# Four plain gate/up tiles more per feed-forward block, two Strassen units fewer, and new orders at the seams

**Profile.** The page is one execution under the profiler, slowest core; times in us unless marked ns, Lnnn a source line. Parts: engine busy times, 40 slices in busy tenths (PEclk is TensorE's granted clock), DMA queues, the critical chain, the costliest instruction groups (busy, mean ns, idle before and its releaser), DMA issues.

```text
span 2793.5 us, 57247 instructions
## 1 busy us (share of the span) xinstructions
PE 2671.8 (96%) x17722; PEld 2610.1 (93%) x17722; DVE 1781.4 (64%) x2655; ACT 1107.2 (40%) x2009; POOL 961.4 (34%) x783
## 2 busy tenths in 40 slices
PE   7899999999999889999979999999999997999998
PEld 7899999889999789999979999998899997999997
DVE  5988823575444798882478887255644458888725
ACT  4444523333332544452344444132333344444413
POOL 3655502140001465550246553031300034655312
PEclk8999999999999999999989999999999998999998
DMA  3223223122223123223213232232122221322322
GB/s 102 73 81 87 80 84 84 54 76 67 74 73 91 31 76 90 77 78 89 82 29 90 86 90 79 75 89 72 48 75 75 77 77 31 91 78 87 89 71 89
DMA packets 435455, 212.80 MB, mean 76 GB/s; under 512 B 45017, under 2 KB 433595, under 8 KB 435259
## 3 DMA queue, kind: packets, MB, share of 16 engines
q1 hardware_dynamic: 431652, 207.27, 25.8%
q10 hardware_dynamic: 3638, 3.51, 0.4%
HBM read 207.21 MB, written 5.29 MB: 76 GB/s over the span
## 4 chain that ended last, share of the span: by engine, by line
PE 79%; DVE 11%; issue 6%; ACT 2%; DVEq 1%; POOL 1%; DMA 0%; ACTq 0%; SPq 0%; POOLq 0%
PE ps L704 10%; PE ps L705 10%; PE ps L706 10%; PE ps L645 9%; PE ps L647 8%; PE ps L646 8%; PE ps L794 6%; PE ps L795 6%; PE ps L796 6%; PE ps L691 4%; DVE mid_lo L1846 2%; DVE h L1636 2%; DVE x_r L1618 2%; PE ps L841 1%; DVE w_lo L1600 1%
## 5 line engine op out<-in xcount | busy, mean ns | idle before, releaser
L704 PE MATMUL ps<-x_r,w_hi 128*128 128x320 f32 x1920 | 600.2, 313 | 28.9 <-DVE x_r L1687 17.0
L2256 POOL TENSOR_TENSOR w_lo<-raw,w_hi 128x512 fp32r<-128x512 f32 x320 | 457.0, 1439 | 474.6 <-ACT w_hi L1063 472.9
L706 PE MATMUL ps<-x_r,w_lo 128*128 128x320 f32 x1920 | 596.5, 311 | 0.0
L1600 DVE TENSOR_TENSOR w_lo<-raw,w_hi 128x1024 fp32r<-128x1024 f32 (+1 forms) x224 | 279.9, 1256 | 341.6 <-ACT w_hi L1071 341.4
L705 PE MATMUL ps<-x_r,w_hi 128*128 128x320 f32 x1600 | 496.5, 310 | 0.0
L794 PE MATMUL ps<-mid_hi,w_hi 128*128 128x320 f32 x1408 | 440.5, 313 | 10.6 <-DVE mid_lo L1846 10.5
L796 PE MATMUL ps<-mid_hi,w_lo 128*128 128x320 f32 x1408 | 437.8, 311 | 0.0
L795 PE MATMUL ps<-mid_lo,w_hi 128*128 128x320 f32 x1408 | 437.7, 311 | 0.0
L2212 POOL TENSOR_TENSOR acc_y<-acc_y,sq 128x320 f32<-128x320 f32 x96 | 94.3, 982 | 989.4 <-ACT sq L1081 987.6
L1071 ACT ACTIVATE w_hi<-raw 128x1024 fp32r<-128x1024 f32 (+1 forms) x232 | 236.4, 1026 | 458.3 <-PE ps L796 294.9
L704 PEld LDWEIGHTS ps<-x_r,w_hi 128*128 128x128 f32 x1920 | 363.4, 189 | 36.7 <-DVE x_r L1687 19.4
(11 more groups left out here) (213 smaller groups left out, 4969.6 us busy)
## 6 DMA issues: line engine op xcount, KB each, us to landing
raw<-in_ffn_w_gate_dram SPq DMA_DIRECT2D x360, 128.0 KB, 2.3
raw<-in_ffn_w_up_dram SPq DMA_DIRECT2D x360, 128.0 KB, 2.3
raw<-in_ffn_w_down_dram SPq DMA_DIRECT2D x348, 128.0 KB, 2.2
raw<-in_w_in_dram SPq DMA_DIRECT2D x304, 128.0 KB, 2.3
raw<-in_w_branch_dram SPq DMA_DIRECT2D x64, 128.0 KB, 2.7
raw<-in_w_out_dram SPq DMA_DIRECT2D x64, 128.0 KB, 2.2
raw<-in_ffn_w_down_dram SPq DMA_DIRECT2D x68, 64.0 KB, 1.9
rows<-in_x_prompt_dram SPq DMA_DIRECT2D x4, 512.0 KB, 5.6
```

The lines of the kernel that those rows point to most:

```text
L704: pe.matmul(bank(b), wh, lhs(0, k), start=begin and k == 0, stop=False, skip_group_check=True)
L706: mm = pe.matmul(bank(b), wl, lhs(0, k), start=False, stop=k == QK - 1, skip_group_check=True)
L1600: dve.tensor_tensor(w_cols(1, hi_slot, 0, nk), raw_cols(raw_slot, 0, nk), f32(w_cols(0, hi_slot, 0, nk)), ALU.subtract).then_inc(w_split, 1)
L2256: pool.tensor_tensor(w_cols(1, slot, k0, k0 + QK), src, f32(w_cols(0, slot, k0, k0 + QK)), ALU.subtract).then_inc(ws_lo, 1)
```

**Starting point.**

| | us |
|---|---|
| median of 3 runs | 2794.66 (2794.41 to 2794.68) |
| the profiled execution | 2795.28 |
| its span in the trace | 2793.5 |
| PE busy | 2671.8 (96%) |
| DVE, ACT, POOL busy | 1781.4, 1107.2, 961.4 |
| TensorE clock granted, mean | 0.974 of full speed |

**Computes.**

```python
h = h + 0.5 * rmsnorm(swiglu(rmsnorm(h, g[0]), f1g, f1u, f1d), g[1])   # FFN 1, hidden width 2816
h = h + rmsnorm(mixer(rmsnorm(h, g[2])), g[3])                         # pool, attention, conv, gates
h = h + 0.5 * rmsnorm(swiglu(rmsnorm(h, g[4]), f2g, f2u, f2d), g[5])   # FFN 2
# swiglu(x) = (silu(x @ w_gate) * (x @ w_up)) @ w_down
```

**Patch.**

- `PLAIN = 4`: the hidden tiles 0 to 3 are plain. Four more weight tiles (gate and up of hidden tiles 2 and 3) go through a new function `extra_four` on PE, 192 matmuls of 320 columns, between `first_four` and the units; they use the same slots 0 to 3, so ACT splits them (`extra_high`) when the last group of `first_four` on that slot is done, and DVE makes their low parts (`extra_low`). `UNITS` is 18, the loop has eight rounds.
- `first_four` computes half 1 by x tile: for each of the eight x tiles three weight tiles, high and low, then the fourth weight tile, then the pass with the low x. Banks of half 1 are 0, 4, 6 and 7. This holds for the mixer too.
- DVE scales half 0's results (`scale_first(0)`) before the low parts of half 1's x, not after; the four `difference`s move from POOL to DVE; the x sums and their splits are made beside the extra tiles. ACT's order follows.
- The four products silu(gate)*up of half 0 and half 1 of the plain tiles (`head_mid`), now eight, go one into each round of the loop.
- All low parts of half 1's hidden tiles are made by DVE. Six, not two, low parts of half 0 come before `last_quarters` of the last unit, and `first_quarters` after it comes before the tiles 13 to 21.
- In the seams the low parts of half 0's x, the last weight splits and the inverse for x come before `new_h` of half 1, which is one run of eight tiles. In the mixer one group comes before the transposes.

```diff
-UNITS = NF - 2
+PLAIN = 4
+UNITS = NF - PLAIN
+        FIRST_BANKS = ((0, 1, 2, 3), (0, 4, 6, 7))
+        EXTRA_BANKS = (1, 2, 3, 5, 4, 6, 7, 1)
...
+                low_of_x(0)
+                pe.wait_ge(inv_x_made, 2 * n + 1)
+                for k in range(KD):
+                    pe.wait_ge(x_hi_made, 16 * n + 8 + k + 1)
+                    for s in range(1, 4):
+                        for w_part in range(2):
+                            one(1, w_part, 0, s, k, w_part == 0 and k == 0)
+                pe.wait_ge(evac, g + 4 + 1)
+                for k in range(KD):
+                    for w_part in range(2):
+                        one(1, w_part, 0, 0, k, w_part == 0 and k == 0)
+                low_of_x(1)
+
+            def extra_four(w0, g, n):
+                free = [g + 6, g + 7, g + 8, None, g + 10, g + 11, g + 12, g + 13]
+                for s in range(4):
+                    pe.wait_ge(w_split, w0 + HEAD_T + s + 1)
+                    for hf in range(2):
+                        j = 2 * s + hf
...
+                        for k in range(KD):
+                            for w_part, x_part in ((0, 0), (0, 1), (1, 0)):
+                                mm = pe.matmul(bank(EXTRA_BANKS[j]), w_tile(w_part, s, k), x_op(x_part, k, hf),
...
+                first_half(sm - 1)
...
+                scale_first(0)
+                x_lows(sm - 1, l, 4 * n)
                 inverse(sm - 1, 3)
+                for k in range(QK):
+                    difference(k)
+                extra_low(0)
+                for k in range(QK):
+                    sums12(k)
+                second_half(sm - 1)
+                scale_first(1)
+                extra_low(1)
+                for k in range(QK):
+                    sums12_low(k)
+                scale_extra(0)
+                extra_low(2)
                 w0_low(0, 0)
...
                 with dve.Fori(0, UNITS // 2 - 1) as i:
+                    head_mid(i)
                     body(1, i * 2 + 1, i)
                     body(2, i * 2 + 2, i + 1)
...
-                for k in range(7, 9):
+                for k in range(7, 13):
                     mid_low(k, 0)
                 last_quarters(u, u, i)
-                for k in range(9, 13):
+                chunk_low(2)
+                first_quarters(u + 1, u + 1, i + 1, only12=True)
+                for k in range(13, NF):
                     mid_low(k, 0)
-                for k in range(1, 13, 2):
+                for k in range(14):
                     mid_low(k, 1)
```

More of the change, by code:

```diff
@@ L521, in unit @@
                         load(2 * (u % 2) + j, columns(w_ffn[n][u % 2], l, 0, KD, i * (2 * P) + j * P, 2 * (u % 2) + j), free[j])
-                unit(0, 1, [(w_split, w0 + 1), (w_split, w0 + 2)])
-                unit(1, 1, [(w_split, w0 + 3), (w_split, w0 + 4)])
+                for s in range(HEAD_T):
+                    load(s, columns(w_ffn[n][s % 2], l, 0, KD, (2 + s // 2) * P, s), (w_split, w0 + s + 1))
+                for u in range(2):
+                    unit(u, PLAIN // 2, [(w_split, w0 + HEAD_T + 2 * u + 1), (w_split, w0 + HEAD_T + 2 * u + 2)])
                 with sp.Fori(1, UNITS // 2) as i:
@@ L527, in ffn @@
                         free = (ws_lo, ws0 + i * 10 + 5 * (e - 1))
-                        unit(e, i + 1, [free, free])
+                        unit(e, i + PLAIN // 2, [free, free])
                 def chunk(c, col, free):
@@ new lines, in one, with low_of_x @@
+                def one(hf, w_part, x_part, s, k, start, stop=False):
+                    return pe.matmul(bank(FIRST_BANKS[hf][s]), w_tile(w_part, s, k), x_op(x_part, k, hf), start=start, stop=stop,
+                                     skip_group_check=True)
+                def low_of_x(hf):
+                    for s in range(4):
+                        stand((hf, 8 + s))
+                        for k in range(KD):
+                            if s == 0:
+                                pe.wait_ge(x_ready, 16 * n + 8 * hf + k + 1)
+                            mm = one(hf, 0, 1, s, k, False, k == KD - 1)
+                        mm.then_inc(group_done, 1)
@@ new lines, in first_four @@
+                for w_part in range(2):
+                    for s in range(4):
+                        stand((0, 4 * w_part + s))
+                        if w_part == 0:
+                            pe.wait_ge(w_hi_made, hi_n + s + 1)
+                            pe.wait_ge(evac, g + s + 1)
+                            if s == 2:
+                                pe.wait_ge(sq_made, SQUARES * n + y_squares)
+                        else:
+                            pe.wait_ge(w_split, w0 + s + 1)
+                        for k in range(KD):
+                            if w_part == 0 and s == 0:
+                                pe.wait_ge(x_hi_made, 16 * n + k + 1)
+                            one(0, w_part, 0, s, k, w_part == 0 and k == 0)
@@ L921, in mixer @@
                 mm.then_inc(turned, 1)
[L922 to L923 removed]
+                pe.wait_ge(evac, g + 12)
                 alone(pe)
@@ L2000, in mixer @@
                         what, hf = i % 4, i // 4
-                        q = FIRST_BANKS[what] if hf == 1 and what < 2 else what
+                        q = FIRST_BANKS[hf][what]
                     else:
```

356 lines of the change are left out of this document (166 added, 190 removed).

**Effect.** The edit saved 4.1% of the run time.

The changed kernel takes 2678.43 us in the median (2677.49 to 2683.44), the kernel before on the same chip 2794.67 (2794.41 to 2794.72): a ratio of 0.9588, 95% interval 0.9571 to 0.9604, 116 us less. The forecast was 2683.5, from 2666 to 2714.

What follows compares the result with a forecast made beforehand. It took PE, busy 96% of the span, as the bound, with losses at stage starts. From 2795.3 us, -85 for the FFNs, -14 for mixers and -12 for down gave 2684 profiled, 2683.5 median, range 2666 to 2714.

Steps and rivals of the forecast that it cites:

- the starts and units: FFN starts, up to unit 0, and units: starts +20 us, two units less each -98.4, small gaps -7, together -85.
- the last unit's add: End of the units: four more low parts ahead of `last_quarters`, whose first sum PE already awaited by 0.78 us: +1.6 us.
- Down: Down projection: waits on low parts of silu tiles go, 4.4 us each; net -2.8 each after the late add, some -12.
- Mixers: Two mixer starts: 43.67 us each becomes 36.4, with a stall of 2 left; gain 7 each, 14 in all.
- GpSimd's squares: FFN starts behind a mixer: PE waits for POOL's squares, needed one matmul group earlier; +2.5 us, twice.
- Half 1 by x tile: First tiles, half 1: each x tile feeds 6 matmuls, 0.88 us, so PE's waits for x tiles go.
- Scaling first: FFN starts: half 0 scaled straight after `new_h`, needed 7.0 us into half 1, so the 5.40 us wait goes.
- The spare of the extra tiles: FFN starts: DVE's next low part is ready 1.1 us before PE needs it, so no stall.
- the first rival: DVE too slow among the extra tiles: low part 3 to 4 us late in each FFN, 2712 us; chance 0.22.
- Unit 0: Preparation beside the extra tiles: first snapshot late by 0 to 0.5 us, other operands at least 1 us early.
- the second rival: Unit 0 still stalls, its gaps moving behind the extra tiles: 4*11 = 44 us back, 2733 us with clock; chance 0.08.
- Loop: Units' loop: one `head_mid` per round hides in 2.15 us of idle DVE, costing 0; 51 us if nothing hid it.

Runs made afterwards that it cites:

- after_again: The changed kernel itself run once more, unchanged, on the same chip as three later experiments: 2678.47 us.
- pass_order: The changed kernel with half 1 of the first four tiles again worked pass by pass instead of x tile by x tile: 2696.85 us.
- scale_late: The changed kernel with VectorE making the eight low parts of half 1's x ahead of the scaling of half 0, in the FFNs: 2685.82 us.
- pass_and_scale: The changed kernel with half 1 pass by pass and also the low parts of x ahead of the scalings: 2693.73 us.
- slack: The changed kernel with an unused VectorE sum of some 4 us added ahead of the second extra tile's low part in each FFN start: 2694.21 us.
- no_extra: The changed kernel with its new orders but without the extra tiles: two plain gate/up tiles, 20 units, `head_mid`s ahead of the loop: 2732.81 us.
- pool_back: The changed kernel with the four differences and the low parts of half 1's even silu tiles back on GpSimd: 2690.76 us.
- inv_early: The changed kernel with VectorE's reciprocal and diagonal for y's second half made earlier in all seams: 2692.71 us.

**Why the prediction was right.**

*The sum.* By the stages of the table: four FFNs, -85 for the starts and units and +6.4 for the last unit's add, make -78.6, measured -78.9. Down at -4.4 each, -17.6, measured -19.8 with the end of the kernel in it. Mixers -14, measured -14.1. The profiled execution was forecast at 2684 and took 2683.44. That close a hit is in part luck: the median lies 5 us below it and not 0.6 as before, which is the miss of the median (2678.43 for 2683.5). By `after_again` this is the clock: but for the first start, which waits for inputs, its stages are the same, save 0.5 to 1.5 us each in the five where only the first profile has a half-clock stretch. In `after_again` the four FFNs are 82.8 us shorter than in before, so that the sum's -78.6 is 4 us too small there. The mechanisms that it counts are the ones in the trace.

*Terms that erred and cancelled.* The four starts to the end of unit 0 are 317.6 for 315.7: 82.6, 78.7, 76.0 and 80.3, where I had 82.7, 78.5, 76.0 and 78.5; the last has the half-clock stretch of 3.4 us, and at 80.3 us lies outside the 75.5 to 79 us that were named as the sign. The units behind them gained the 2 us back. Behind a mixer I had 2.5 us for GpSimd's squares: it is 0.87 for them and 1.46 for DVE's diagonal, the right size with half of its cause missed. The mixer start itself was 35.0 for 36.4, but the stretch at half clock, 1.5 us, fell into the next stage; together it is as forecast.

*Half 1 by x tile.* Right: no wait for an x tile in half 1 in after (at the kernel's start half 0 waits for inputs), and `pass_order` brings the 1.07 us rhythm and 4 us a start back.

*Scaling first.* The wait went, as forecast. The reason was half wrong: I gave all of it to DVE's order and the 7.0 us of work ahead of it, and `scale_late` with `pass_and_scale` show that the order is worth 1.1 to 1.3 us of waiting, and only together with the x-tile order. The faster low parts and the later need of a scaled bank took the rest, in shares that no run separates. The low parts of x took 4.12 us where I had 5.

*The spare of the extra tiles.* Forecast 1.1 us, worked out from single rows; measured 1.55. DVE and PE in after at the start at 1340, the second extra tile's low part and the first matmul that needs it:

```profile
1376.62 1.22 DVE L1649 TENSOR_TENSOR w_lo<-raw,w_hi 128x1024 fp32r<-128x1024 f32 x1
1379.36 0.46 PE L729 MATMUL ps<-x_r,w_hi 128*128 128x320 f32 x2
```

This was the step on which the first rival (0.22, 2712 us) hung. It didn't decide, but `slack` shows what it would have cost: 2.5 us of waiting in each start, and the total grows by 16.

*Unit 0.* No stall, where 0 to 0.5 was given. `no_extra` shows the size that the second rival had in mind: 13.1 us of waits for each FFN, where I had 11 for the old chain, though the largest of them is for bank 0 and not for an operand.

*Loop.* Right: the two-unit window has 24.61 us with DVE busy 22.14. No round waits.

*Down.* The waits on low parts went. For half 1 that is, by `pool_back`, since DVE has them; the new order that should have removed the 1.86 us for half 0 was not undone in any run. The add moved to 2.40 us, which is 0.78 + 1.6 to 0.02 us. In three of four places a half-clock stretch of 3.4 us follows that gap (the windows above), which the term of +1.6 left out; other terms of the FFN were too dear by about as much.

*VectorE and GpSimd.* The page "SBUF — State Buffer" of the Trainium skill (SBUF: two separate sides) says that whichever of the two engines starts first holds the shared ports for the whole instruction. The 1.90 us split in `after_again`, which began at 470.27 while an add that began at 469.93 was running, agrees. The 5.11 us add in `inv_early` doesn't end with one instruction of the other engine: it waited through a row of them. The forecast's "it costs only where POOL is still busy" was right on where; that one order can cost 4 us of waiting there, it didn't have.

**What to carry to other kernels.**

When a stage's operands can be prepared only after the stage before it frees its slots, a few tiles of plain work between the two can be worth more than the saving of the algorithm they displace: here 24 extra matmuls (3.5 us) bought a net 14 us in each FFN against the one order that was run without them, and at least 10 by the estimate. Work out from single rows when each prepared tile is ready and when it is needed: the spare so forecast was 1.1 us and measured 1.55. And before an instruction is moved earlier to end a small wait, look at what runs beside it on the other engines: in `inv_early` the same instructions in another order held a GpSimd add up for 3.4 us more, and the reordering cost 14 us where it was to save 5 to 7.

**What the runs showed of the hardware that I had not expected.**

A GpSimd add of 128x320 took 5.11 us while VectorE worked through a row of instructions, where it took 1.74 in another order of the same instructions and 0.88 with VectorE idle. The last is the final add of squares in after:

```profile
2638.39 0.88 POOL L2280 TENSOR_TENSOR acc_y<-acc_y,sq 128x320 f32<-128x320 f32 x1 [8.80 <-ACT sq L1120]
```

Behind the same gap of 2.40 us the granted clock was about 0.5 for 3.4 us in three of the four windows shown and stayed at 1.00 in the second (1182 us). In `after_again` it stayed at 1.00 behind all four: the down part behind the gap at 308 us was 1.1 us shorter than in the first profile, and the units' stages with the gaps at 1622 and 2493 us 1.5 us each. The same gap of the same kernel doesn't always cost the same; a change that leaves gaps of 2 us behind is uncertain by some 1.5 us for each. Four half-clock stretches are in the first trace of after and not in the second (at 310, 1624, 2222 and 2498 us). The stages that hold them are 6.1 us longer, and the spans differ by 5.7 us, which is nearly the whole distance between the fastest and the slowest execution of after (6 us). The executions without a trace can't be read this way.
